# Expert weight refills given as two half-row transfers instead of one

## What was changed

Every refill behind the first 24 units is now issued as two transfers, the left half of every row and then the right half, into the same slot, on the same queue, both adding to the slot's semaphore. The count that users wait for grows by 16 for each refill of the slot. The first loads of the slots and the `HALVES` slot are as before.

```diff
@@ -494,7 +494,8 @@
         def arrived(n):
-            return (32 if home_of(n) == HALVES else 16) * loads_of(n)
+            return (32 if home_of(n) == HALVES else 16) * loads_of(n) + (
+                0 if home_of(n) == HALVES else 16 * max(loads_of(n) - loaded_ahead[home_of(n)] - 1, 0))
@@ -572,6 +573,10 @@
                 if at == HALVES:
                     for h, space in enumerate(slots[at].halves):
                         sp.dma_start(space, units_in[n][:, h * UNIT // 2:(h + 1) * UNIT // 2]).then_inc(slot_loaded[at], 16)
+                elif n > IN_TURN[DEEP - 1]:
+                    for h in range(2):
+                        half = slice(h * UNIT // 2, (h + 1) * UNIT // 2)
+                        sp.dma_start(slots[at][:, half], units_in[n][:, half]).then_inc(slot_loaded[at], 16)
                 else:
                     sp.dma_start(slots[at], units_in[n]).then_inc(slot_loaded[at], 16)
```

## The computation

```python
def hier_moe(h, w_rg, b_rg, w_re, b_re, w_gate, w_up, w_down):
    g_p, g_idx = lax.top_k(jax.nn.softmax(g_logits, axis=-1), 1)
...
    e_top, e_idx = lax.top_k(e_logits, TOP_K_IN_GROUP)
    gate = g_p * jax.nn.softmax(e_top, axis=-1)
...
    def expert_block(args):
        xb, e = args
        return (jax.nn.silu(xb @ w_gate[e]) * (xb @ w_up[e])) @ w_down[e]
```

## Where the time went without the edit

| what | value |
|---|---|
| median of 3 runs | 687.6 us |
| the profiled execution's own time | 688.09 us |
| its span in the profile | 686.2 us |
| TensorE busy | 665.2 us (97%) |
| TensorE weight load, VectorE, ScalarE, GpSimd busy | 538.4, 353.5, 293.1, 149.1 us |
| packets of the DMA queue of SyncE | 26,064, for 180.69 MB |
| bytes read from HBM | 179.70 MB |
| mean granted TensorE clock | 0.995 of full speed |

### Profiler output for the unedited kernel

The page is one execution under the profiler, slowest core; times in us unless marked ns, Lnnn a source line. Parts: engine busy times, 40 slices in busy tenths (PEclk is TensorE's granted clock), DMA queues, the critical chain, the costliest instruction groups (busy, mean ns, idle before and its releaser), DMA issues.

```text
span 686.2 us, 12104 instructions
## 1 busy us (share of the span) xinstructions
PE 665.2 (97%) x4941; PEld 538.4 (78%) x4941; DVE 353.5 (52%) x574; ACT 293.1 (43%) x484; POOL 149.1 (22%) x148
## 2 busy tenths in 40 slices
PE   6999999999999999999999999999999999999985
PEld 5998886999999999987999999987555555555533
DVE  6369545666666666676555455584533323232223
ACT  5244556364444444456473534443223222322223
POOL 0597856033333333332004000000000000000000
PEclk9999999999999999999999999999999999999998
DMA  8961324655555555541553346979999999999994
GB/s 341 425 269 61 124 85 165 242 184 184 189 184 182 185 188 182 190 173 59 184 185 136 144 181 271 373 294 403 404 420 423 417 421 421 420 418 422 419 420 187
DMA packets 26257, 181.46 MB, mean 264 GB/s; under 512 B 2912, under 2 KB 3168, under 8 KB 5216
## 3 DMA queue, kind: packets, MB, share of 16 engines
q1 hardware_dynamic: 26064, 180.69, 67.4%
q10 hardware_dynamic: 144, 0.07, 0.0%
HBM read 179.70 MB, written 1.05 MB: 263 GB/s over the span
## 4 chain that ended last, share of the span: by engine, by line
PE 87%; DMA 4%; DVE 4%; POOL 2%; issue 1%; ACT 1%; SPq 0%; POOLq 0%; DVEq 0%; ACTq 0%
PE psum L705 51%; PE psum L1310 7%; PE psum L1334 5%; PE psum L1294 4%; PE psum L1326 4%; PE psum L1317 4%; DMA junk<-units_in 3%; PE psum L692 1%; PE psum L668 1%; DVE ffn_w_low L548 1%; DVE arena L2274 1%; PE psum L1051 1%; POOL first_odd L1945 1%; DMA const<-const_in 1%; PE psum L744 1%
## 5 line engine op out<-in xcount | busy, mean ns | idle before, releaser
L548 DVE TENSOR_TENSOR ffn_w_low<-ring,ffn_w_high 128x2048 fp32r<-128x2048 f32 x55 | 131.2, 2386 | 111.0 <-ACT ffn_w_high L543 110.8
L543 ACT ACTIVATE ffn_w_high<-ring 128x2048 fp32r<-128x2048 f32 x56 | 107.4, 1918 | 141.2 <-PE psum L705 141.1
L705 PE MATMUL psum<-ht_high,ffn_w_high 128*128 128x256 f32 x552 | 156.9, 284 | 0.8 <-DVE ffn_w_low L548 0.8
L705 PE MATMUL psum<-ht_low,ffn_w_high 128*128 128x256 f32 x552 | 156.2, 283 | 0.0
L705 PE MATMUL psum<-ht_high,ffn_w_low 128*128 128x256 f32 x552 | 156.2, 283 | 0.0
L705 PEld LDWEIGHTS psum<-ht_high,ffn_w_high 128*128 128x128 f32 x552 | 105.9, 192 | 2.5 <-DVE ffn_w_low L548 1.2
L705 PEld LDWEIGHTS psum<-ht_low,ffn_w_high 128*128 128x128 f32 x552 | 105.9, 192 | 0.3
L705 PEld LDWEIGHTS psum<-ht_high,ffn_w_low 128*128 128x128 f32 x552 | 105.9, 192 | 0.0
L2590 DVE SCALAR_TENSOR_TENSOR weighted<-psum,arena,weighted 128x512 fp32r<-128x512 f32 x31 | 23.3, 751 | 67.8 <-ACT weighted L1831 67.8
L1982 POOL TENSOR_TENSOR arena<-arena 128x512 f32<-128x512 f32 x10 | 28.6, 2863 | 119.3 <-ACT arena L1678 96.9
L1809 ACT ACTIVATE arena<-psum,arena 128x512 f32<-128x512 f32 x32 | 22.0, 687 | 55.3 <-PE psum L1310 51.1
(11 more groups left out here) (399 smaller groups left out, 1236.2 us busy)
## 6 DMA issues: line engine op xcount, KB each, us to landing
ring<-units_in SPq DMA_DIRECT2D x93, 1024.0 KB, 4.9
arena<-units_in SPq DMA_DIRECT2D x33, 1024.0 KB, 19.0
spare_units<-units_in SPq DMA_DIRECT2D x10, 1024.0 KB, 18.5
small_units<-units_in SPq DMA_DIRECT2D x9, 1024.0 KB, 18.7
early_unit<-units_in SPq DMA_DIRECT2D x4, 1024.0 KB, 17.1
HN<-units_in SPq DMA_DIRECT2D x4, 1024.0 KB, 17.7
rows<-units_in SPq DMA_DIRECT2D x4, 1024.0 KB, 18.5
features_unit<-units_in SPq DMA_DIRECT2D x4, 1024.0 KB, 20.1
```

Of the source, the lines that this page charges most:

```text
L543: nc.scalar.activation(parts_slot(n)[0], w, ACT.Copy).then_inc(hi_ready, 1)
L548: nc.vector.tensor_tensor(l, ring[:, n % RING, :], h.bitcast(fp32), SUB).then_inc(lo_ready, 1)
L705: last = mm(o, l[a], r[b], start=start and (a, b) == pairs[0], stop=stop and (a, b) == pairs[-1])
```

## On the chip

New time over old: 1.008, so slower.

| | before | after |
|---|---|---|
| median | 687.69 us (4 runs, 687.2 to 688.09) | 693.15 us (4 runs, 692.78 to 693.7) |
| ratio after / before | | 1.008, 95% interval 1.0068 to 1.0092 |
| span in the profile | 686.2 us | 691.8 us |
| mean granted clock | 0.995 | 0.998 |
| packets of SyncE's queue | 26,064, for 180.69 MB | 36,000, for 180.70 MB |

What follows compares the result with a forecast made beforehand. The prediction took the DMA engines' rate over the experts' stage as the bound. It summed 687.6 us plus 0 to 1.7 us for lost rate, with no wait removed, and predicted 688.2 us, range 686.4 to 691.0.

Steps and rivals of the forecast that it cites:

- Who sets the end: Experts' stage, from 520 us: the DMA engines' rate, 420 to 421 GB/s, sets the end, not how many transfers carry the bytes.
- No gain from splitting: At the split refills: no wait is removed, since both halves must land before a unit is used.
- The strongest way to the other side: Last units: shorter queue keeps 16 engines closer together, landing 2 us earlier, kernel 685.6 us; faster by over 0.2%: chance 0.13.
- The size of the loss in rate: Over the 69 split refills, about 172 us of traffic: half a per cent to one per cent hardly excluded, 0.9 to 1.7 us.
- the 8,800 more packets: In the 69 split refills: 69 x 128 more packets, of half the size, and no byte more.
- The sample: Kernel before, refills already two transfers of 512 KB: around one landing 423 GB/s against 420 beside it, excluding a large loss.
- The 1% upper bound: Over the 69 split refills: top of the rate loss hardly excluded by the sample, 1.7 us.

## Review

### Why the prediction was wrong

**The cause.** Each of the 69 split refills moves its 1 MiB in 256 packets of 4 KB instead of 128 of 8 KB, and a packet has a fixed cost of about 9 ns on its DMA engine besides its bytes. Eight more packets per engine and refill cost about 70 ns, on engines that have no idle time from 520 us to the last unit. The rate fell from 420 to 409 GB/s, the last unit landed 5.7 us later, and the kernel went from 687.69 to 693.15 us. What shows that it is the packets: a kernel with one transfer per refill, but 4 KB packets, also had 409 GB/s and took 692.53 us; one with two transfers of 4 KB packets that read HBM in sequence had 409 GB/s and took 692.7 us; one with four transfers of 2 KB packets had 386 to 388 GB/s and took 703.5 us.

**Who sets the end: right.** The prediction said that the DMA rate of the experts' stage sets the end and that any loss of rate goes almost whole into it. The sum of 69 x 0.070 us is 4.8 us, the measured loss 5.46 us, and the landing of the last unit moved as far as the span, 5.7 and 5.6 us. (The 665.65 us that it gave for a landing in the kernel before is when TensorE went on; the landing was at 665.61 us.)

**No gain from splitting: right.** A unit is used only when both halves have landed. The strongest way to the other side, an earlier landing because a shorter queue holds the 16 engines together, did not show: the bytes in the queue fell (26.7 to 15.0 us from issue to landing, where the prediction had 10 to 12 us), and the last landing came later. The shorter queue is not what cost the rate either: in the kernel before, at 520 to 545 us, refills landed 15.5 to 18.0 us after their issue, and the rate was 420 GB/s. Nor are the engines closer together at the end. From where the DMA share falls below 1 it reads, microsecond by microsecond, 0.91, 0.53, 0.42, 0.28 and 0.02 in the kernel before (672 to 677 us), and 0.69, 0.55, 0.31 and 0.06 in the kernel after (678 to 682 us): about the same three or four us.

**The size of the loss in rate: wrong, and this is the step that failed.** The prediction took it as 0 to 1% of 172 us, 0 to 1.7 us, because around the landing of a refill that was already split in the kernel before the rate was "no lower than the 420 beside it". It had counted the 8,800 more packets, but gave them no price of their own. The loss measured 2.8% (2.496 to 2.566 us a unit), 4.8 us over the 69 refills and 5.46 us in the kernel's time; the range ended at 691.0 us. The sample could not bear that conclusion. The DMA view of the kernel before, 655 to 666 us, where this refill lies:

```profile
DMA packets 774, 4.60 MB, mean 418 GB/s; under 512 B 85, under 2 KB 85, under 8 KB 341
```

341 less 85 are the 256 packets of 4 KB, 1.05 of 4.60 MB. An extra 0.07 us in these 11 us is 0.6%, or 3 GB/s. In the 5 us that the prediction read, 660 to 665 us, lie 216 of them; by 9 ns for every second one they would take away 1.2%, or 5 GB/s. But the 5 us windows of the same trace from 520 to 665 us differ by 10 GB/s, and those of 1 us in the same place by 41:

```profile
600.00:605.00 5.00, 5.00 (x45) 3.63 (x48) 2.40 (x4) 0.69 (x1) 0.00 (x0) 1.00 1.01 414
615.00:620.00 5.00, 5.00 (x48) 2.38 (x44) 1.72 (x5) 1.60 (x3) 0.00 (x0) 1.00 1.02 424
...
662.00:663.00 1.00, 0.37 (x4) 0.00 (x0) 0.15 (x1) 0.00 (x0) 0.00 (x0) 1.00 0.98 397
663.00:664.00 1.00, 0.86 (x8) 0.16 (x8) 0.00 (x0) 0.00 (x0) 0.00 (x0) 1.00 1.07 438
```

The 1% upper bound had no row behind it at all. The same trace held a far better estimate in its packet durations: 159 ns for 4 KB, 309 ns for 8 KB. 2 x 159 - 309 = 9 ns, and 69 x 8 x 9 ns = 5.0 us: 692.6 us, from the 687.6 us that were known.

The Trainium skill, page "DMA: Bandwidth & Descriptors", section "Why small descriptors are slow (HBM only)", gives a fixed overhead of about 3 cycles per packet and 32 bytes of metadata per operation. If both are counted at the 850 MHz and 32 bytes a cycle of its section "Where 436 GB/s comes from", that is 4 cycles or 4.7 ns, an estimate from the page, and 2.6 us for the change. The direction agrees with the runs; the measured 8.8 ns (4.88 us over 69 x 8 packets, with one transfer of 4 KB packets) and 8.5 ns (with four transfers, after the semaphore writes are taken off) are nearly twice as much, and the measurement decides.

**What stays open.** The second transfer itself, with one more 9 ns write to a semaphore per engine, should cost 69 x 9 ns = 0.6 us. The changed kernel had 693.15 us, the one with a single transfer 692.53 us, the one that read HBM in sequence with two transfers 692.7 us. That fits 0 to 0.6 us, but the runs do not separate it. A kernel with two transfers of whole rows was to show it, but it also cut each transfer down to 64 neighbouring partitions, and took 804.61 us; it does not price the second transfer. Nor was it tried how much of the fixed 9 ns belongs to the read from HBM and how much to the write to SBUF.

### What to carry to other kernels

Where the DMA engines have no gap, the number of packets is a term of the time: packets x fixed cost / 16 engines, even at 4 KB a packet (here 9 ns beside 150 ns for the bytes). Take the fixed cost from the durations of single packets of two sizes in the trace, not from the rate of a window in which a few of them are diluted. It is an estimate: at 2 KB a packet the durations gave 21 us where 15.85 us were measured, since small packets overlap more. A cut between rows keeps the packets whole, but the one that was tried, into twice 64 neighbouring partitions, cost 90 to 132 us, against 5.46 us for half rows; a cheaper cut was not found here.

### What the runs showed of the hardware that was not expected

- A transfer of 64 x 8 KB into 64 neighbouring partitions ran at 232 to 252 GB/s from 520 to 600 us with all engines shown busy; the 128-partition transfers of the kernel before ran at 420 GB/s. The kernel took 804.61 us instead of 687.65 us. With it TensorE's granted clock averaged 0.62 of 2.4 GHz at 560 to 600 us, where TensorE waited for units and was busy for 28.15 of 40 us; it was at full speed in the stretch before, in which it was busy throughout.
- The packet durations lie on a line: 86, 159 and 309 ns for 2, 4 and 8 KB are 9 to 13 ns plus 36.5 to 37.5 ns per KB, which is 27 to 28 bytes per ns and engine.
- The order of reading in HBM, every second 4 KB or 512 KB in a row, made no difference to the rate: 409 GB/s both ways.
- What stands in the queue depends on the shape: at 520 to 640 us a refill to the arena landed 26.7 us after its issue as one transfer of 8 KB packets, 18.4 us as one of 4 KB packets, and 15.0 us for half of it; the rate did not follow this, only the size of the packets: in the kernel before it was 420 GB/s at 15.5 to 18.0 us in the queue too.
